# Order of work at the layer begins, in the tail and within every step of a two-layer recurrent decoder on eight cores

### What does this kernel compute?

```python
def layer(x, p):                       # cut from the reference
    h = rmsnorm(x, p.norm)
    q, f, i, za, qb, kb, vb, zb, gk, uc, zc = split(h @ p.w_in)
    # HGRN2: forget gate with a lower bound; o, S = gated recurrence(q, 1 - f, i, log f)
    # GLA:   the same recurrence with a low-rank gate, log a = logsigmoid(...) / 16
    # S5:    complex diagonal recurrence, y = gelu(C x + D u), y = y * sigmoid(y @ w_glu)
    o = concat(head_rmsnorm(oA) * silu(zA), head_rmsnorm(oB) * silu(zB), yC * silu(zC))
    return x + o @ p.w_out
# recurrences: S_t = diag(a_t) S_{t-1} + k_t v_t^T,  o_t = S_t^T q_t, in chunks of 64 tokens
# after two layers: final rmsnorm. Outputs: y and all final states, prompt and sample
```

### What was edited?

1. Every step: VectorE's `mix(2*Pm1+1)` goes from ahead of `mask_H(2*P0)` to behind it, and layer 1's `final(2*Pm3+1)` from ahead of it to behind `state_out(2*P0)`. On TensorE `blocks_G(P1)` is split: its first half goes ahead of `att_G(2*P0)`, the second stays.
2. Steps with an odd pair: VectorE's `s5_scan(Qi)` goes from behind `mix(2*P0)` to ahead of `state_out(2*P0+1)`.
3. Start: `tables_G(0, 0)` goes from step -1 (ahead of `scans(0)`) to step 0 behind `state_out(0)`. `tables_C` gets other scratch buffers (in T4), so `mix` no longer waits for it.
4. Last step of each layer (7 and 16): `s5_out` and `gelu` of the layer's last S5 block are done at its end, y4 lying in the buffer E1; `exps` of a layer's first pair waits until the gather has read it. `scale_win(1, 0)` and `reduce_o` go ahead of the residuals; the outputs' squares and `final` go to step 17. The weights' third part is issued in step 7 instead of 8.
5. Bubble (step 8): `mix(15)` and `sample_mix(0)` ahead of the scans, the scans ahead of the gates, `tables_bias`, `scale_win(1, 2)`, the residuals, `tables_F`, `tables_B` and `sample_res(0)`; on ScalarE the tables' exponentials (`tables_mag`) are split from the sines and come after `log_f`, `log_g`, hT and `tanh_glu`; on TensorE `x_transposes` and `s5_glu` come behind `lg`. `tables_C(1)` goes to step 9, two parts each ahead of `scale_x(20)`, of `rstd_o(16)` and of `rstd_o(17)`; `weights_glu(1)` goes from step 9 to 10.
6. Tail: the last two tiles' residual input is loaded into xin and hT[0], so it waits for no store; `sample_out(1)`, `sample_mix(1)`, `sample_res(1)` and the squares and final of pair 14 go to the front of step 17.

```diff
@@ tensor_program
-                if Qo is not None:
+                if Qo is not None and Qo % 4 < 3:
                     s5_out(Qo, 0)
                     s5_out(Qo, 1)
...
+                if P1 is not None:
+                    blocks_G(P1, (0,))
+                if P0 is not None:
                     att_G(2 * P0)
                     state(2 * P0)
                 if Qi is not None:
                     s5_in(Qi, 1)
                 if P1 is not None:
-                    blocks_G(P1)
+                    blocks_G(P1, (1,))
...
+                if i == NP:
+                    x_transposes(2 * P2)
+                    s5_glu(Qo, 0)
+                    s5_glu(Qo, 1)
...
+                if P0 is not None and P0 % NP == NP - 1:
+                    s5_out(P0 // 2, 0)
+                    s5_out(P0 // 2, 1)
@@ scalar_program
                 if P % NP == 0:
                     a.wait_ge(*act_p.at("lnc", P // NP))
+                    a.wait_ge(s["y4"], 1024 * (P // NP))
...
+                if i == NP:
+                    move_hT(2 * P2)
+                    silu_set()
+                    tanh_glu(Qo, 0)
+                    tanh_glu(Qo, 1)
+                    square_x(2 * P2 + 1)
+                    lnexp_set()
+                    tables_mag(1)
@@ vector_program
                 if i == -1:
                     scale_win(0, 2)
-                    tables_G(0, 0)
...
                 if i == NP:
-                    tables_lb(1)
                     tables_EF(1)
+                    sample_mix(0)
+                    scans(P1)
+                    s5_gate(Qo, 0)
+                    s5_gate(Qo, 1)
+                    tables_bias(1)
+                    scale_win(1, 2)
+                if G[1] == TAIL[1]:
+                    sample_mix(1)
+                    sample_res(1)
+                    final(2 * (Pm2 - 1))
                 if P0 is not None:
                     qk_tilde(P0)
                     state_decay(P0)
                     state_in(2 * P0)
-                if Pm1 is not None and P0 is not None:
-                    mix(2 * Pm1 + 1)
                 Pm3 = pair_at(i - 3)
-                if Pm3 is not None and Pm3 >= NP:
+                if P0 is None and Pm3 is not None and Pm3 >= NP:
                     final(2 * Pm3 + 1)
...
                 if P0 is not None:
                     mask_H(2 * P0)
+                if Pm1 is not None and P0 is not None:
+                    mix(2 * Pm1 + 1)
                 if Qi is not None:
                     s5_e(Qi, 0)
                 if P0 is not None:
                     mask_G(2 * P0)
                     state_out(2 * P0)
+                    if Pm3 is not None and Pm3 >= NP:
+                        final(2 * Pm3 + 1)
...
                     mask_G(2 * P0 + 1)
+                if Qi is not None:
+                    s5_scan(Qi)
+                if P0 is not None:
                     state_out(2 * P0 + 1)
                     mix(2 * P0)
...
-                if Qi is not None:
-                    s5_scan(Qi)
+                if last:
+                    if P0 < NP:
+                        scale_win(1, 0)
+                    reduce_o(2 * P0 + 1)
                 if Pm2 is not None:
                     residual(2 * Pm2)
@@ gpsimd_program
-                if i == NP:
-                    weights_in(1, 2)
...
+                if i == NP + 1:
+                    tables_C(1, 0, 0)
+                    tables_C(1, 0, 1)
                 if P2 is not None:
                     scale_x(2 * P2)
...
                 if P2 is not None:
                     scale_x(2 * P2 + 1)
+                if i == NP - 1:
+                    weights_in(1, 2)
@@ sync_program
+                if Pm1 is not None and Pm1 % 2:
+                    y_back(Pm1 // 2)
+                if Pm2 == NP * NL - 2:
+                    r_load(NTOT - 2)
+                    r_load(NTOT - 1)
```

More of the change, by code:

```diff
@@ L981, in scalar_program @@
                     move_T(2 * P0, 2)
-                if P2 is not None:
+                if P2 is not None and i != NP:
                     square_x(2 * P2)
@@ L1046, in scalar_program @@
                         sample_eG(l)
-                if Pm2 is not None and Pm2 >= NP:
+                if Pm2 is not None and Pm2 >= NP and not last:
                     square_y(2 * Pm2 + 1, nx)
@@ L1477, in vector_program @@
                 Qo = Pm1 // 2 if Pm1 is not None and Pm1 % 2 else None
+                Qg = Qo if i != NP else None
                 G = [i - pos(NP * l) for l in range(NL)]
+                last = P0 is not None and P0 % NP == NP - 1
                 if i == -2:
@@ L1568, in vector_program @@
                         sample_read(l, 9)
-                if P1 is not None:
+                if P1 is not None and i != NP:
                     scans(P1)
@@ L1576, in vector_program @@
                 if i == NP:
+                    tables_F(1)
                     tables_B(1)
+                    sample_res(0)
                 for l in range(NL):
```

250 lines of the change are left out of this document (137 added, 113 removed).

### What did one profiled run look like?

One profiled execution on the slowest core, in us unless ns is written; L12 is line 12 of the kernel. 1 busy time (PEld: TensorE's weight loads), 2 busy tenths in 40 slices (PEclk: granted clock), 3 DMA queues, 4 the chain that ended last, 5 costly groups with the idle time before them and its releaser, 6 DMA issues.

```text
span 1085.6 us, 20693 instructions; the slowest of 8 cores (1073.4 to 1085.6 us)
## 1 busy us (share of the span) xinstructions
PE 750.7 (69%) x6513; PEld 483.4 (45%) x6566; DVE 707.8 (65%) x1198; ACT 522.2 (48%) x937; POOL 409.1 (38%) x378
## 2 busy tenths in 40 slices
PE   0546687988868887765345988798849687866152
PEld 0424465655554555434222646555527364634121
DVE  5587657563877686767386776756586859677433
ACT  2534656664736373533361565664554637362212
POOL 3284322211276227632065212321265724660200
PEclk9876879998989898977687979799988889897666
DMA  9960100204142303394702251201224311421023
GB/s 168 180 115 20 27 25 23 69 15 128 45 125 64 115 24 109 106 196 67 183 16 66 62 124 40 90 11 44 92 74 120 95 59 30 125 71 40 17 83 118
DMA packets 69801, 86.39 MB, mean 80 GB/s; under 512 B 44480, under 2 KB 49632, under 8 KB 69184
## 3 DMA queue, kind: packets, MB, share of 16 engines
q1 hardware_dynamic: 62288, 67.16, 20.9%
q0 software_dynamic: 7408, 17.90, 10.5%
...
## 4 chain that ended last, share of the span: by engine, by line
PE 43%; DVE 22%; issue 14%; DMA 9%; ACT 6%; SPq 3%; POOL 2%; DVEq 1%; ACTq 0%; POOLq 0%
PE pA L359 16%; PE pA L385 9%; PE pR L539 4%; DMA win<-w_in 3%; DMA xin<-y 2%; DMA xin<-xp 2%; DVE xr L1071 2%; PE pR L424 2%; DVE win L1077 1%; DVE m L1068 1%; DVE ob L1410 1%; DVE attH L1068 1%; PE pA L557 1%; PE pA L628 1%; DVE SGp L1068 1%
## 5 line engine op out<-in xcount | busy, mean ns | idle before, releaser
L359 PE MATMUL pA<-hT,win 128*128 128x256 bf16 (+2 forms) x1792 | 241.7, 300 | 23.2 <-ACT qs L718 11.1
L359 PEld LDWEIGHTS pA<-hT,win 128*128 128x128 bf16 (+2 forms) x1792 | 204.9, 119 | 51.6 <-issue 28.7
L385 PE MATMUL pA<-win,hT 128*128 128x512 bf16 x738 | 186.7, 409 | 26.5 <-DVE xr L1071 15.5
L385 PEld LDWEIGHTS pA<-win,hT 128*128 128x128 bf16 x768 | 76.5, 104 | 120.3 <-issue 50.1
L1619 POOL TENSOR_SCALAR rs_h<-rs_h 128x12 f32<-128x12 f32 x32 | 26.2, 819 | 235.9 <-DVE rs_h L1315 235.9
L1619 POOL TENSOR_SCALAR rs_x<-rs_x 128x1 f32<-128x1 f32 x32 | 9.5, 298 | 253.2 <-ACT xs L718 253.2
L1620 POOL TENSOR_TENSOR rs_h<-rs_h,mhalf 128x12 f32<-128x12 f32 x32 | 81.1, 2535 | 4.8
L718 ACT ACTIVATE vv<-pA 128x512 bf16<-128x512 f32 x64 | 30.5, 489 | 78.2 <-PE pA L385 78.1
L718 ACT ACTIVATE qk<-pA 96x512 f32<-96x512 f32 x32 | 18.4, 588 | 100.0 <-PE pA L359 100.0
L424 PE MATMUL pR<-Gq,Gk 32*128 32x128 bf16 x192 | 19.5, 236 | 64.7 <-DVE attH L1068 59.2
L347 PE MATMUL pA<-cb_sb,xs 128*128 128x128 bf16 x256 | 22.2, 237 | 53.8 <-POOL xs L1701 53.8
...
## 6 DMA issues: line engine op xcount, KB each, us to landing
...
```

The source lines that it names most:

```text
L359: i = pe.matmul(A[a][0:w, b * 256:(b + 1) * 256], lhsT=win[:, k, c:c + w], rhs=hT[P % 2][:, k, :], start=(k == 0), stop=(k == 7))
L385: i = pe.matmul(A[a][:, :], lhsT=hT[P % 2][:, k, c * 128:(c + 1) * 128], rhs=win[:, k, C_IA + 512 * n:C_IA + 512 * n + 512], start=(k == 0 ...
```

### How fast was the old version?

| | us |
|---|---|
| median of 3 runs | 1087.11 (1086.75 to 1087.85) |
| profiled execution | 1086.73 |
| its slowest core's span (core 2) | 1085.6 |
| spans of the 8 cores | 1073.4 to 1085.6 |
| PE busy, core 2 | 750.7 (69%) |
| VectorE, ScalarE, POOL busy, core 2 | 707.8, 522.2, 409.1 |

### Did it help?

Change in run time: -7.8%.

| | before | changed |
|---|---|---|
| median, us | 1087.48 | 1002.05 (1001.83 to 1002.15) |
| profiled execution, us | 1086.73 | 1002.15 |
| spans of the 8 cores, us | 1073.4 to 1085.6 | 977.5 to 1001.1 |

The ratio is 0.9216 [0.9195, 0.9237], so 85.4 us faster. The forecast was 979 in a range of 962 to 1012: the range holds, its middle was 23 us low. Executions in which the cores of one die ran longer at a lower granted clock, as one of 1050.84 us did here, are left out of this and all later comparisons.

The account below looks back on a forecast made before the run. TensorE was seen held by waits for VectorE's mask in steady steps and thin at start, bubble and tail. Terms 8.5 + 43.0 + 35 - 7.5 + 30.4 = 109.4, taken as 108, gave 979 us from 1086.7; range 962 to 1012.

Parts of the forecast that it names:

- start: Kernel start: tables_G's first half leaves the path ahead of the scans, mostly covered in step 0; 8.5 us, between 6 and 10.8.
- step 7 and bubble: Between the layers: waits for gather, exponentials and sample_out and contention with tables_C fall; 35 us, between 20 and 40.
- step 9: Layer 1's first step: tables_C moved there delays operations queued behind it on POOL; 7.5 us lost, between 0 and 20.
- tail: Last tile's state_out to end: early gather 12.3, sample_out 8.4, residual without store 9.7; sum 30.4 us, between 18 and 34.
- the scan's: Odd-pair steps: s5_scan fills VectorE's wait ahead of U; net 1.4 or 2.6 us a step, 10.8 in all.
- the steady 43.0: Steady steps: 32.2 us from earlier masks and split G blocks plus 10.8 from the earlier s5_scan.
- the rivals: Wait only moves, about 1017 (0.17); layer's begin gives little, 1006 (0.13); lock, 1000 (0.05); slower, 1104 (0.02).
- The stretch from step 9 to 16: Sign in the later profile: steps 9 to 16 shorter by 20 us, with step 9 itself longer by 7.
- the masks' part: Steps 4 to 6, 11, 13 to 15: mask_H ahead of mix, half the G blocks ahead of att_G; 32.2 us, between 17 and 59.2.
- att_G's wait: TensorE's wait for VectorE's mask attH, 59.2 us in 14 waits before; expected under 25 us in all.
- the rival of the lock: Step 9: VectorE fully blocked beside POOL's tables_C, 21 us more lost, 1000 us in all; chance 0.05.
- The early gather: Tail: y4's gather starts at about 1008 instead of 1020.11, as S5's output is made at step 16's end; 12.3 us.

Follow-up runs that it names:

- c0: The changed kernel again, unchanged, timed a second time: 992.68 and 997.61 us, ratio 0.913.
- the nine kernels: All kernels measured that have the three steady moves; their steps 10 to 15 take 315.5 to 323.8 us, 320.7 in the middle.
- e4: Changed kernel with all three steady moves undone (mix and final ahead of mask_H, G blocks whole, s5_scan late in six steps): 1025.59 us, 0.9441.
- the three singles: Changed kernel with one steady move undone each: mix and final first, 1002.48 us; G blocks whole, 998.40 and 1005.33; s5_scan late, 1001.80.
- f1: Changed kernel with tables_G(0, 0) back ahead of the first scans, and sample_out(1), its mix and residual back at step 17's end: 1005.79 us, 0.9246.
- f2: Changed kernel with the weights' third part issued in step 8 again and the last tiles' residual input back in xr behind a store: 1003.28 us, 0.9232.
- e9: Changed kernel with s5_out and gelu of each layer's last S5 block back in the following step, the y4 buffer kept: 996.3 us, 0.9131.
- e5: Changed kernel with all six parts of layer 1's tables_C back at the end of the bubble: 1007.64 us, 0.9236.
- b2: Changed kernel with sample_out's big product behind s5_glu in the tail, bubble waits filled, tables_C after step 9's Hq and ahead of rstd_o(16): 989.08 us, 0.9099.
- b3: As b2 in bubble and tail; in step 9 tables_C parts follow scale_x(20) and rstd_o(16), tables_G(1) wholly behind mask_H(17): 988.25 us, 0.9065.

### Why the prediction came out as it did

| term | predicted | first timing | c0 |
|---|---|---|---|
| start | -8.5 | -5.7 | -4.2 |
| steps 1 to 6 | -18.6 | -15.0 | -14.6 |
| step 7 and bubble | -35 | -32.7 | -33.2 |
| step 9 | +7.5 | +8.5 | +8.0 |
| steps 10 to 15 | -24.4 | -14.4 | -22.7 |
| tail | -30.4 | -27.3 | -27.5 |
| sum | -109.4 | -86.6 | -94.2 |

The second row holds the wait gains of steps 4 to 6 and the scan's of 1, 3 and 5, the fifth the others of the steady 43.0. Each stage moved in the direction that was forecast, and none of the rivals took place. What failed are sizes of terms, and in the bubble and the tail also part of the reasons: those sums came near while a part named in each gave nothing by itself, so their closeness is in part luck. The stretch from step 9 to 16, which I had 20 us shorter in all, was 6 and 15.

**The steady sum, 43.0.** It was 37.3 in c0, 29.4 in the first timing, and 32 with the middle of the nine kernels for steps 10 to 15. The mechanism holds: e4 gives it all back, and in layer 0 the three singles add up. Mis-sized was the masks' part: 32.2 us, by giving each step all that its own wait and VectorE's waits allowed. The masks and the G split give 2.9 + 7.4 = 10.3 us back in layer 0, where steps 4 to 6 had 13.2 in my sum; the scan gives 4.3 for 5.4. And att_G's wait didn't fall under 25 us as I said it would: 34.1, in 15 waits of up to 3.5. What is left are many small ones, since m and mixb no longer stand ahead of the mask but Z and the rest of VectorE's queue still do. Of the 8 us by which the first timing's steps 10 to 15 exceed c0's, 3.9 are step 13's two lengths and the rest steps 10 and 11, where die 1 had its low clock.

**The start, 8.5.** This is the term whose working was wrong: it costed tables_G at 5.8 us behind a wait of 5.19, and gave nothing to the slow company that moves with it. In step 0 tables_G takes 7.3, and the stretch from Hq to attG, in which POOL's tables_C now meets more products, 1.3 more: 3.5 us instead of 0.6. The early scans are real (step 0 begins 11 us sooner, 73.5 for 84.5), and step 0 then takes 5.3 us more (51.8 for 46.5), 1.8 of it further back in the step. Of the start's 5.7 the move of tables_G explains 1.5 to 3; that the rest, 2.7 us in f1, comes from tables_C's new scratch is a guess, as it wasn't tried.

**Step 7 and bubble, 35.** 33, but the reasons that I gave most don't show. I had put it down to the gather and the weights: undoing the weights' issue changed nothing (f2), undoing the early y4 changed 0.3 us (e9). In e9 the gather is issued at 473.6 to 479.8 us all the same, for 473.8 to 479.7 in c0. The two weren't undone together, so it isn't excluded that either alone is enough. tables_C's departure is worth 5.6 here (e5), near my 6.7. The X wait of 14.72 is gone in all of them: what stays in common is the new order of VectorE's, ScalarE's and TensorE's work. I didn't undo that order, so its 27 us or so are argued, from what the other parts leave over. VectorE now waits 9.73 us at the scans for ScalarE's log_f; in b2 and b3, which put work into that wait, 1.31 us of it are left, and the bubble is 5.4 shorter.

**Step 9, +7.5.** +8 to +8.5, near the forecast, which had put it down to POOL's queue. The transposes waited 5.61 us for xs once. But VectorE lost as much: summed over its rows in step 9, about 7 us. How much of the 8 each makes up wasn't separated: b3 took attH's wait away and step 9 still took 54.2 us. VectorE's tables_G and what follows it run beside tables_C, on core 6 of the first timing:

```profile
541.63 1.32 DVE L1119 TENSOR_TENSOR V<-mixT,xx 128x512 f32<-128x512 f32 x1
...
547.17 0.68 DVE L1119 TENSOR_TENSOR yg<-mixT,xx 128x512 f32<-128x512 f32 x1
...
554.37 1.01 DVE L1119 TENSOR_TENSOR attH<-pR,cb_sb 128x384 bf16<-128x384 f32 x2 [0.24 <-DVE Z L1119]
```

And POOL in the same microseconds:

```profile
541.32 1.09 POOL L1723 TENSOR_TENSOR T<-mixT,xx 128x384 f32<-128x384 f32 x1
...
547.06 1.70 POOL L1757 TENSOR_SCALAR xs<-xin,rs_x 128x1024 bf16<-128x1024 f32 x1 [0.17 <-POOL rs_x L1681]
548.73 1.26 POOL L1722 TENSOR_TENSOR T<-mixT,xx 128x384 f32<-128x384 f32 x1
```

V takes 1.32 us beside T, and 0.67 where POOL waits (c0, at 99.67 us); T takes 1.26 us for its 0.84 when it meets VectorE's product. Which side pays varies: yg has its 0.68 beside xs, and then xs takes 1.70 us for 1.12 (b2, at 537.65). attH, with one input in PSUM, takes 1.01 us beside T and without it. b2 has the cleanest rows, VectorE and POOL at the begin of step 9:

```profile
527.49 1.29 POOL L1726 TENSOR_TENSOR T<-mixT,xx 128x384 f32<-128x384 f32 x1 [8.28 <-DVE Hq L1123]
528.00 1.33 DVE L1123 TENSOR_TENSOR Gq<-qk,GE 96x512 bf16<-96x512 f32 x1
528.75 1.27 POOL L1727 TENSOR_TENSOR T<-mixT,xx 128x384 f32<-128x384 f32 x1
529.26 1.32 DVE L1123 TENSOR_TENSOR Gk<-qk,lgp 96x512 bf16<-96x512 f32 x1
```

From 527.49 to 530.58, 3.09 us, four products ran that take 2 x 0.84 and 2 x 0.67 = 3.02 us alone. So the two engines take turns, each product waiting for the one that the other has begun, and what looks like half speed is a loss of the whole overlap. The Trainium skill, SBUF — State Buffer, "Who interferes with whom", says that a VectorE instruction with two SBUF inputs contends with a GpSimd instruction that reads SBUF, that one with at most one SBUF input, outside the 2-port modes, does not, and that the pair is held as an exclusive lock. The trace agrees, instruction by instruction. What didn't happen is the size that the rival of the lock (0.05) gave it, 21 us: VectorE doesn't stand for the whole 28.4 us of tables_C, it loses a turn for each of its own products there. The doubling in the earlier trace rows and the lock were one mechanism, not two.

**The tail, 30.4.** 27.3. The residual without the store's detour gave 9.0 for 9.7 (f2) and sample_out 6.9 for 8.4 (f1). The early gather, 12.3 in my sum, gives 0.4 alone (e9). What remains of the 27.3, 11 us, isn't isolated. The failed step is that I added sample_out's and the gather's gains though the one moves into the other's place: sample_out ahead of s5_glu, which starts 2 to 5 us earlier without it (f1). b2, which among other things puts sample_out's big product behind s5_glu, gave 6.1 us more.
